# First mixer: gates, tables and triangle moved forward, scores ahead of values, second state rotation on GpSimd

## The diff under test

All of it lies in `first_mixer`, but for the order of its loads.

- Loads and fills: the blocks `q` and `k` are loaded and filled before `v`. The four half fills of `v` move from between the steps that lead to the triangle to behind the attention's exponentials, between the products and updates of levels 5 and 6.
- Gates: the eight small matmuls of `wab` come right behind `qkv0` and `qkv1` and get a copy of their own; gates, cumulated gates and `dec` follow ahead of the roots of q and k.
- Tables: they start before the row parameters have landed (the two sums for lambda are taken out and come later), and their steps are called at other places.
- Triangle and scans: `ssm_of(0)` is opened behind the triangle's mask instead of ahead of it. The second rotation of each of the four scans (two products of 128x512, a difference and a sum of 128x256) is done by GpSimd, with its own tiles. The scan of group 3 stands behind level 5 of the inverse, and all that follows from `y` (gelu, GLU) stands behind it. On TensorE `y_of(2, 3)` stands ahead of `products(6)`, and the GLU ahead of the attention's product with `v`.
- Start: five more short warm matmuls; the first fill waits for each quarter of `hnT` by itself.

The diff, cut to its core:

```diff
@@ first_mixer, TensorE
+            for k in range(KT):
+                ins = mm(B[2][:, 256:264], hnT[:, k, :], col("wab").rearrange("p (k c) -> p k c", k=KT)[:, k, :], k == 0)
+            ins.then_inc(u_done.sem, 1)
             cols_fill("qkv2", 0, B[5][:, 0:256], True)
             cols_fill("qkv2", 1, B[5][:, 0:256], False)
...
-            rows_fill("v0", 0, B[7][:, 0:256], range(4), True)
-            rows_fill("v0", 1, B[7][:, 0:256], (0, 1), False, False)
...
-            rows_fill("v0", 1, B[7][:, 0:256], (2, 3), False)
...
-            rows_fill("v1", 0, B[7][:, 256:512], range(4), False)
...
-            rows_fill("v1", 1, B[7][:, 256:512], range(4), False)
...
-            y_of(2, 3)
+            y_of(1)
             products(4)
             updates(4)
+            pe.wait_ge(att_exp.sem, 1)
+            rows_fill("v0", 0, B[7][:, 0:256], range(4), True)
             products(5)
+            rows_fill("v0", 1, B[7][:, 0:256], range(4), False)
             updates(5)
-            pe.wait_ge(cst_ready.sem, 1)
+            rows_fill("v1", 0, B[7][:, 256:512], range(4), False)
+            y_of(2, 3)
+            products(6)
+            rows_fill("v1", 1, B[7][:, 256:512], range(4), False)
+            updates(6)
+            pe.wait_ge(pd_ready.sem, 1)
+            for hd in range(HEADS):
+                ins = turn(B[0][:, hd * P:(hd + 1) * P], probs0[:, hd, 0, :])
+            ins.then_inc(pT_done.sem, 1)
+            pe.wait_ge(consts_ready.sem, 2)
             pe.wait_ge(*yT_ready(0, 1))
             mm(B[2], two0, row("glb"))
...
-            pe.wait_ge(pd_ready.sem, 1)
-            for hd in range(HEADS):
-                ins = turn(B[0][:, hd * P:(hd + 1) * P], probs0[:, hd, 0, :])
-            ins.then_inc(pT_done.sem, 1)
-            products(6)
+            pe.wait_ge(fill_act.sem, 8)
             pe.wait_ge(pT_ready.sem, 1)
             for hd in range(HEADS):
                 ins = mm(B[1][:, hd * P:(hd + 1) * P], pT0[:, hd, :], vbuf[:, 0, hd * P:(hd + 1) * P])
             ins.then_inc(ao_done.sem, 1)
-            updates(6)
@@ ssm_of(j), VectorE
-                X, E, A, Z = s5b[0], s5b[1 + j % 2], s5b[3], s5b[4]
+                X, E, A, Z = scan0[j % 2], s5b[1 + j % 2], s5b[3], s5b[4]
...
                         V.tensor_tensor_scan(X[:, m, r, :], bc(mag[:, mt:mt + 1], [P, P]), E[:, m, r, :], 0.0,
                                              ALU.mult, ALU.add)
+                V.drain().then_inc(scan_ready.sem, 1)
+                V.tensor_copy(carry[:, :, j:MT:4].rearrange("p r m -> p m r"), X[:, :, :, P - 1])
                 yield
-                fence()
-                V.tensor_copy(carry[:, :, j:MT:4].rearrange("p r m -> p m r"), X[:, :, :, P - 1])
-                V.tensor_tensor(A, X, ph_c, ALU.mult)
-                V.tensor_tensor(Z, X, ph_s, ALU.mult)
-                fence()
-                V.tensor_tensor(E[:, :, 0, :], A[:, :, 0, :], Z[:, :, 1, :], ALU.subtract)
-                V.tensor_tensor(E[:, :, 1, :], A[:, :, 1, :], Z[:, :, 0, :], ALU.add)
-                V.drain().then_inc(s5_ready.sem, 1)
@@ first_mixer, VectorE, from the triangle on
+            step()
+            step()
+            opening = ssm_of(0)
+            next(opening)
+            later(2)
+            next(opening)
+            inverse(1)
+            inverse_turned(1)
             for _ in opening:
                 pass
+            later(3)
...
+            last = ssm_of(3)
+            next(last)
+            later(6)
             dve.wait_ge(att_exp.sem, 1)
...
             inverse(5)
             inverse_turned(5)
+            for _ in last:
+                pass
             dve.wait_ge(att_p1.sem, 1)
...
             V.drain().then_inc(pd_ready.sem, 1)
+            dve.wait_ge(yc_ready.sem, 1)
...
+            V.drain().then_inc(y_arg.sem, 1)
+            inverse_turned(6)
+            dve.wait_ge(*y_tanh(0, 1))
+            V.scalar_tensor_tensor(s5w0, s5w0, 1.0, s5y0, ALU.add, ALU.mult)
+            V.drain().then_inc(yT_ready.sem, 1)
@@ GpSimd
+        def scans_turned(j):
+            X, E = scan0[j % 2], s5b[1 + j % 2]
+            ph_c = bc(phase_c[:, j:MT:4, :][:, :, None, :], [P, 2, 2, P])
+            ph_s = bc(phase_s[:, j:MT:4, :][:, :, None, :], [P, 2, 2, P])
+            pool.wait_ge(scan_ready.sem, j + 1)
+            nc.gpsimd.tensor_tensor(scan_c, X, ph_c, ALU.mult)
+            nc.gpsimd.tensor_tensor(scan_s, X, ph_s, ALU.mult)
+            nc.gpsimd.drain()
+            nc.gpsimd.tensor_tensor(E[:, :, 0, :], scan_c[:, :, 0, :], scan_s[:, :, 1, :], ALU.subtract)
+            nc.gpsimd.tensor_tensor(E[:, :, 1, :], scan_c[:, :, 1, :], scan_s[:, :, 0, :], ALU.add)
+            nc.gpsimd.drain().then_inc(s5_ready.sem, 1)
+
         for m in range(2):
             nc.gpsimd.memset(wmat[:, m, :], 0.0)
         nc.gpsimd.memset(sbd[:, :, :], 0.0)
         nc.gpsimd.drain().then_inc(pool_made.sem, 1)
+        for j in range(4):
+            scans_turned(j)
```

More of the change, by code:

```diff
@@ L481, in _build @@
     permd = keyT[:, 0, 0, :]
+    scan0 = [s5b[0], sel[:, 0:512].rearrange("p (m r t) -> p m r t", m=2, r=2)]
+    scan_c, scan_s = (sel[:, 512 * n:512 * n + 512].rearrange("p (m r t) -> p m r t", m=2, r=2) for n in (1, 2))
     probs0 = uring[:, 0, :].rearrange("p (h m k) -> p h m k", h=HEADS, m=2)
@@ L677, in first_mixer, with cols_fill @@
             B = [bank(n) for n in range(8)]
-            def cols_fill(name, half, o, fresh, js=(0, 1), last=True, turned=None):
+            def cols_fill(name, half, o, fresh, js=(0, 1), last=True, turned=None, piecewise=False):
                 tile, landed, value = first_slot(name, half)
@@ L684, in cols_fill @@
                     for k in range(4):
+                        if piecewise and j == js[0]:
+                            pe.wait_ge(trT_ready.sem, k + 1)
                         ins = mm(o[:, (j - js[0]) * P:(j - js[0] + 1) * P], tile[:, k, j * P:(j + 1) * P],
@@ L769, in first_mixer @@
                 mm(B[7], warm[:, 0:P], warm)
+            for _ in range(WARM_SHORT):
+                mm(B[7][:, 0:P], warm[:, 0:P], warm[:, 0:P])
             pe.wait_ge(x_in[0].sem, 16)
-            pe.wait_ge(diag_ready.sem, 1)
+            pe.wait_ge(consts_ready.sem, 1)
             for half in range(2):
@@ L784, in first_mixer @@
             pe.wait_ge(convm_ready.sem, 1)
-            pe.wait_ge(fill_act.sem, 1)
+            pe.wait_ge(fill_act.sem, 2)
             conv(0, 0, 4, B[6])
-            pe.wait_ge(fill_act.sem, 2)
+            pe.wait_ge(fill_act.sem, 3)
             conv(0, 4, 6, B[7])
[L789 to L793, removed]
             pe.wait_ge(cst_in.sem, 16)
@@ L798, in first_mixer @@
             ins.then_inc(nat_done.sem, 1)
+            mm(B[1], ident, bc(negT[:, None, :], [P, HEADS, P]))
+            pe.wait_ge(*gbc_ready(0, 1))
+            mm(B[3][:, 264:268], tri, gg)
+            for hd in range(HEADS):
+                ins = mm(B[1][:, hd * P:(hd + 1) * P], gbc[:, hd, :], tri, False)
+            ins.then_inc(gcum_done.sem, 1)
             pe.wait_ge(*silu_ready(0, 2))
@@ L819, in first_mixer @@
             ins.then_inc(keyT_done.sem, 1)
-            rows_fill("v1", 0, B[7][:, 256:512], range(4), False)
+            rows_fill("z", 1, B[3][:, 0:256], range(4), False)
             pe.wait_ge(*kb_ready(0, 1))
@@ L841, in first_mixer @@
             ins.then_inc(ti_done.sem, 1)
-            cols_fill("q0", 1, B[6][:, 0:256], False)
-            pe.wait_ge(fill_act.sem, 4)
+            cols_fill("q1", 0, B[6][:, 256:512], False)
+            pe.wait_ge(fill_act.sem, 5)
             products(1)
-            cols_fill("q1", 0, B[6][:, 256:512], False)
+            cols_fill("q1", 1, B[6][:, 256:512], False)
             updates(1)
+            pe.wait_ge(*dec_ready(0, 1))
+            pe.wait_ge(bu0_read.sem, 1)
+            bu_of((1, B[1]), (2, B[0]))
+            cols_fill("k0", 0, B[7][:, 0:256], True)
+            products(2)
+            cols_fill("k0", 1, B[7][:, 0:256], False)
+            updates(2)
+            cols_fill("k1", 0, B[7][:, 256:512], False)
             pe.wait_ge(tables_ready.sem, 1)
-            pe.wait_ge(*ngc_ready(0, 1))
             y_of(0)
+            products(3)
+            cols_fill("k1", 1, B[7][:, 256:512], False)
+            updates(3)
             pe.wait_ge(bu0_read.sem, 2)
             bu_of((3, B[1]))
[L852 to L862, removed]
             pe.wait_ge(fill_act.sem, 6)
@@ L1283, in add_y, with lam_sums @@
             V.tensor_tensor(h[:, t, :], h[:, t, :], yp, ALU.add).then_inc(y_read.sem, 1)
[L1285 to L1291, removed]
+        def lam_sums():
             V.tensor_tensor_reduce(jk, row("lq1"), row("lk1"), 1.0, 0.0, ALU.mult, ALU.add, lsum[:, 0:1])
@@ L1295, in tables, with lam_value @@
             V.drain().then_inc(lam_sum.sem, 1)
+        def lam_value(layer):
+            dve.wait_ge(lam_exp.sem, layer + 1)
```

(160 more changed lines are left out.)

61 lines of the change are left out of this document (24 added, 37 removed).

## What the kernel has to compute

```python
for layer in range(DEPTH):                       # 2
    proj = rms_norm(h, norm1_g) @ w_in           # qkv, z, a, b, u, q, k, v
    o_a = gdn_mixer(qkv, z, a, b)                # conv + silu, gates, inverse of a unit triangular 128x128 per head
    o_b = s5_mixer(u)                            # 1024 complex states: rotate, scan, rotate back, y = C s, gelu, GLU
    o_c = diff_attn_mixer(q, k, v)               # two softmaxes, p0 - lam * p1, times v
    h = h + concat(o_a, o_b, o_c) @ w_out
    q = rms_norm(h, norm2_g) @ wq                # 8 heads, top 16 of 2 x 128 keys, top 16 of 256 sums
    h = h + sum_k gate * gelu(u_tab[e_k] . x) * v_tab[e_k]   # 128 rows of each table for each token
```

## The kernel as it stood

| what | before |
|---|---|
| median of 3 runs | 1597.43 us |
| the profiled execution, its own time | 1598.62 us |
| its span in the profile | 1596.7 us |
| busy: PE, DVE, ACT, POOL | 978.6, 1109.1, 291.5, 992.2 us |
| DMA | 626.50 MB, mean 392 GB/s |

### One profiled run, no edit

The page is one execution under the profiler, slowest core; times in us unless marked ns, Lnnn a source line. Parts: engine busy times, 40 slices in busy tenths (PEclk is TensorE's granted clock), DMA queues, the critical chain, the costliest instruction groups (busy, mean ns, idle before and its releaser), DMA issues.

```text
span 1596.7 us, 17642 instructions
## 1 busy us (share of the span) xinstructions
PE 978.6 (61%) x5838; PEld 551.5 (35%) x5838; DVE 1109.1 (69%) x2868; ACT 291.5 (18%) x830; POOL 992.2 (62%) x1031
## 2 busy tenths in 40 slices
PE   9986795867724368886744347988764433333335
PEld 8875663533400045653420015755250000000001
DVE  5947989784557987786476766778557767576440
ACT  5333421331100042332110013313110000000000
POOL 0003666776666776557657775656767777777773
PEclk9998888987856679998876678998895566666658
DMA  9527999999999999999999999999999999999997
GB/s 376 201 78 257 394 380 419 419 419 419 419 419 420 403 404 419 419 418 409 419 420 419 419 419 419 404 419 347 419 420 419 419 419 420 419 419 419 420 419 307
DMA packets 172322, 626.50 MB, mean 392 GB/s; under 512 B 19140, under 2 KB 19140, under 8 KB 172232
## 3 DMA queue, kind: packets, MB, share of 16 engines
q0 software_dynamic: 147456, 536.94, 83.1%
q1 hardware_dynamic: 24776, 88.45, 14.2%
HBM read 624.26 MB, written 1.05 MB: 392 GB/s over the span
## 4 chain that ended last, share of the span: by engine, by line
DMA 32%; DVE 25%; POOL 15%; PE 13%; issue 8%; DVEq 4%; ACT 2%; SPq 0%; ACTq 0%; POOLq 0%
DMA uring<-in_u_tab,small 25%; PE ps L589 12%; DVE uring L1756 11%; POOL uring L2564 6%; POOL vring L2564 5%; DMA gd<-in_u_tab,small 3%; DMA vring<-in_v_tab,small 2%; POOL gd L2564 1%; POOL wring L2564 1%; DMA uring<-in_v_tab,small 1%; DVE sel L1720 1%; DMA sa<-in_u_tab,small 1%; DVE small L1724 1%; DMA rows<-in_rows 1%; DVE sel L1716 1%
## 5 line engine op out<-in xcount | busy, mean ns | idle before, releaser
L1756 DVE CUSTOM_DVE_ANT_0 uring<-uring,ps 128x1024 f32<-128x1024 f32 x462 | 558.4, 1217 | 285.1 <-DMA uring<-in_u_tab,small 264.2
L2564 POOL DMA_INDIRECT uring<-in_u_tab,small x462 | 454.1, 983 | 391.5 <-DVE small L1756 175.4
L589 PE MATMUL ps<-vring,wmat 128*32 128x512 f32 x1748 | 319.6, 853 | 367.2 <-DMA vring<-in_v_tab,small 317.5
L2564 POOL DMA_INDIRECT vring<-in_v_tab,small x437 | 417.0, 954 | 153.1 <-issue 127.8
L589 PEld LDWEIGHTS ps<-vring,wmat 128*32 128x32 f32 x1748 | 58.1, 137 | 555.5 <-DMA vring<-in_v_tab,small 382.3
L589 PE MATMUL ps<-hnT,wring 128*128 128x128 f32 x1200 | 152.6, 285 | 3.1 <-ACT hn L2070 2.1
L589 PEld LDWEIGHTS ps<-hnT,wring 128*128 128x128 f32 x1200 | 143.3, 198 | 28.6 <-issue 21.4
L589 PE MATMUL ps<-wring,hnT 128*128 128x512 f32 (+1 forms) x200 | 85.4, 574 | 13.6 <-DMA wring<-in_w_blocks 12.1
L2554 ACT ACTIVATE small<-small 128x32 f32<-128x32 f32 x16 | 3.7, 230 | 455.5 <-DVEq L1765 455.5
L589 PE MATMUL ps<-gd 128*128 128x128 f32 (+1 forms) x508 | 73.3, 297 | 15.7 <-ACT gd L2070 14.0
L589 PEld LDWEIGHTS ps<-gd 128*128 128x128 f32 x508 | 66.6, 205 | 32.2 <-ACT gd L2070 17.8
(11 more groups left out here) (434 smaller groups left out, 1515.2 us busy)
## 6 DMA issues: line engine op xcount, KB each, us to landing
wring<-in_w_blocks SPq DMA_DIRECT2D x120, 512.0 KB, 7.1
vring<-in_w_blocks SPq DMA_DIRECT2D x32, 512.0 KB, 9.6
uring<-in_u_tab,small POOLq DMA_INDIRECT x462, 13.5
vring<-in_v_tab,small POOLq DMA_INDIRECT x437, 11.6
wring<-in_cols SPq DMA_DIRECT2D x3, 512.0 KB, 6.6
h<-in_x SPq DMA_DIRECT2D x2, 512.0 KB, 9.2
keysT<-in_keys SPq DMA_DIRECT2D x2, 512.0 KB, 13.4
rows<-in_rows SPq DMA_DIRECT2D x2, 486.0 KB, 10.3
```

Source lines behind the costliest of these rows:

```text
L589: return nc.tensor.matmul(o, a, b, start=start, stop=True, skip_group_check=True)
L1756: V.tensor_tensor_reduce(row_, row_, xp, 1.0, 0.0, ALU.mult, ALU.add, dots[:, j:j + 1]).then_inc(dot_done.sem, 1)
L2564: nc.gpsimd.indirect_dma_start(dst, None, table, bass.IndirectOffsetOnAxis(ap=index, axis=0)).then_inc(done.sem, 16)
```

## Measured

Run time went up by 0.58%.

The changed kernel took 1606.46 us, the median of 8 runs (1603.87 to 1608.70), beside 1596.90 us for the kernel before in as many (1596.12 to 1598.47). The ratio is 1.0058, with a 95% interval of 1.0047 to 1.0069: slower by 0.6%, or 9.6 us between the medians (9.3 by the ratio), where 1597.0 us and no change had been forecast, and outside the range of 1588 to 1604 us. The profiled execution took 1605.35 us with a span of 1603.5 us; the one of before had 1598.62 and 1596.7 us.

A forecast was written before the change was run, and what follows sets the result against it. The first mixer was taken to bound the kernel where the change acts, with VectorE pacing its front; the earlier triangle and lighter queue were offset by a worse order at the end, sum 0: 1597.0 us, range 1588 to 1604.

The forecast's parts named there:

- the loss or gain in the first mixer shifts the whole time: First mixer: the gather stream starts behind it, so ending its chain sooner or later moves the whole time by as much.
- the triangle would start 8 to 9 us sooner, at 41.5: VectorE in the first mixer: gates first and no fill of v in between start the triangle at about 41.5, not 50.1.
- 8.4 us leave VectorE's queue: VectorE in the first mixer: the second rotations cost it 2.1 us each with waits, so 8.4 us go.
- a rival of 1602 us: First mixer: GpSimd may hold VectorE up while it works, giving 1602 us; slower by over 0.2% had chance 0.29.
- level 5 would end at 83 to 84: Inverse in the first mixer: level 5, waiting behind the first fill of v, ends at 83 to 84 us, not 94.2.
- the first fill of v: TensorE ahead of level 5: it waits for the exponentials; four of its matmuls are a third of 2.75 us.
- 15 us lie from level 5 to the end of the product with v: End of the first mixer: scan, GpSimd rotation, y, gelu, GLU and product take 15 us, ending near 98.5.
- The rotation: Last scan's rotation on GpSimd: no row prices it; one to two times VectorE's 2.1, so about 3.5 us.
- the stretch of y, its copy and gelu with the last update between them: Behind the last rotation in the first mixer, ahead of the GLU: about 6 us.
- roots, mix and output projection are the same: Behind the product with v in the first mixer: the rest is the same as before.

## Review

### Why the prediction was wrong

**The main cause** is the order of the work around the last scan. The changed kernel puts the last of the four scans behind level 5 of the inverse, gives its second rotation to GpSimd (4.2 us, 88.42 to 92.63 us; VectorE needs 2.1), and has TensorE wait 4.87 us for it with level 6, the GLU and the product with v all behind. Moving that one scan ahead of level 5, with all else as changed, brought 1599.83 us: the ratio to the kernel before fell from 1.0058 to 1.0024, which is 5.4 us of the 9.3 that the ratio makes. That holds what the lower clock behind the 4.87 us had cost as well, since with the wait that stretch went too.

**The second cause** is TensorE's clock. Between 78 and 116 us the changed kernel has three stretches in which the granted clock falls below 1.00 after TensorE stood idle for some of the time; the kernel before has one. With the scan moved and TensorE kept busy by matmuls of constants in the waits the clock stayed at 1.00 and the kernel took 1598.04 us, 2.7 us less than without them and level with the kernel before (ratio 1.0007, 0.9998 to 1.0016). The trace shows both levels, 1.2 and 2.4 GHz: with the scan moved alone, a fill of eight rows at 106.40 us took 3.62 us where the granted clock was 0.50, and the same fill 1.89 us where it was 1.00. The Trainium skill, TensorE: Matmul & The Clock Gate, What's actually happening, says that the clock is low by default and that activity releases it. The trace agrees: in the changed kernel a stretch of 5 us in which TensorE was busy for 0.27 us was followed by one at 0.66, and after it the clock was back at 1.00.

**Step by step.** That the loss or gain in the first mixer shifts the whole time: right. The first gather moved by 8.1 us (137.56 to 145.68), the time by 9.6.

That the triangle would start 8 to 9 us sooner, at 41.5: right, it was 41.0.

That 8.4 us leave VectorE's queue: true as a count and worth nothing, since GpSimd held VectorE up by as much. A copy of 128x4 took 1.29 us beside GpSimd instead of 0.17, an instruction of 128x256 with both operands in SBUF 0.94 to 0.98 us instead of 0.42, and the four products of the probabilities 3.15 us instead of 1.13. VectorE worked without a gap up to the maximum of the scores, which the exponentials and level 5 wait for: it began at 73.50 us with the rotations on GpSimd and at 73.70 with all of them back on VectorE, and level 5 ended at 86.85 and at 87.09. Put into the kernel before by themselves, the rotations on GpSimd made it slower by 3.8 us (ratio 1.0023, 1.0014 to 1.0033). I had named this hold-up as a rival of 1602 us and not put it into the sum.

That level 5 would end at 83 to 84: 86.85 was measured, 3.3 us behind the middle of that. About 1.0 us is a row misread: I priced the first fill of v at a third of a row of 2.75 us with a count of 12, so at 0.9 us, but the fill has a count of 8 in the trace and takes 1.89 us at full clock. About 1.8 us are the clock: behind the wait of 2.10 us for the exponentials the fill and the product of level 5 took 2.55 and 1.92 us, and from the start of that fill to the end of level 5 it was 8.8 us, against 7.0 with TensorE kept busy.

That 15 us lie from level 5 to the end of the product with v: this is the step that failed, together with the one before it. It was 18.0 us (86.85 to 104.82). The chain itself, scan, rotation on GpSimd, y, gelu, GLU, product, was named as it is; two terms of its sum were too small. The rotation took 4.2 us for 3.5. And the stretch of y, its copy and gelu with the last update between them, put at about 6 us, took 8.4 (92.73 to 101.11): the matmuls of y and of level 6 behind the wait ran at the lower clock (1.68 and 2.08 us for 1.07 and 1.16), and ScalarE's tanh for the gelu stood behind the turned probabilities, so that it began at 100.07 us although its argument was done at 96.5. With the scan moved and no lower clock there, the same stretch was 6.8 us. The product ended at 104.8 and not at 98.5.

That roots, mix and output projection are the same: the work is. The time was not, with 21.0 us for 19.3 from the product to the first residual sum, with the clock at 0.71 in the stretch from 108 to 113 us.

The three misses, 3.3, 3.0 and 1.6 us, make up the 8.1. The largest part of them, about 1.8, 1.5 and 1.6 us (an estimate from the rows above), has one root: I read durations from rows at full clock and had no term for what new idle stretches do to the matmuls behind them. The rest is the fill that was misread (1.0), the slower rotation (0.7), the tanh that stood behind other work, and about half a us ahead of level 5 that no row was found for.

**What stays open.** The gain of the front, 7.4 us at level 5, is not in the time even with both causes taken away. With the scan moved and TensorE kept busy, 11.4 us (87.95 to 99.38) lie from level 5 to the end of the product with v; before it was 4.1, because y, gelu and GLU now come after level 5. That is read from the traces; putting them back ahead of it was not tried. Nor was the kernel with both the last scan moved and the rotations back on VectorE, so how far the two gains, 5.4 and 2.4 to 3.4 us, add up is open.

### What to carry to other kernels

- Work that is moved out of the way of a chain has to be followed to where it lands. Here a scan that had slack at 78 us was put behind level 5, where TensorE's fixed order made everything wait for it. Ahead of a wait in a strict queue, ask what stands behind it that doesn't need what is waited for.
- Work taken from a queue that bounds can come back as hold-up. Two rotations, 4.2 us, left VectorE's full queue ahead of the maximum of the scores, and it came 0.2 us sooner, because VectorE's instructions beside GpSimd's got longer by as much. Before giving work to GpSimd, list what VectorE does at the same time with both operands in SBUF. And where the result is waited for, the slower engine's own time counts in full: 4.2 us for 2.1.
- When an order leaves TensorE new idle stretches, price the matmuls behind them at the lower clock. And when a duration is read off a row, compare its count: the program's four matmuls were a count of eight.

### What the runs showed of the hardware

- GpSimd takes 1.26 us for a product of 128x512 with two operands in SBUF, VectorE 0.69: a ratio of 1.8. The Trainium skill, GPSIMD Engine Reference, Elementwise — side-by-side cycle accounting, gives 1.96 for a longer operation; the trace agrees in size.
- A copy of 128x4 on VectorE lasts as long as the GpSimd product that starts with it: 1.29 us beside 1.26, where it takes 0.17 alone. VectorE's products with one operand in PSUM weren't lengthened (`L1838`, 0.68 us, at 79.14 us while GpSimd worked). The hold-up goes the other way too: a VectorE product of 128x512 with both operands in SBUF began at 66.52 us and took its usual 0.68, and GpSimd's product that began at 66.54 took 1.79 us instead of 1.26. The Trainium skill, SBUF — State Buffer, Who interferes with whom, says that copies can contend with GpSimd and instructions with two SBUF inputs do, that one with at most one SBUF input mostly doesn't, and that who comes second is blocked for the whole instruction of the other; the rows agree in direction and roughly in size.
- The changed kernel's 8 runs spread over 4.8 us (1603.87 to 1608.70), those of the kernel before over 2.4 beside them, and over 3.4 and 3.8 in the sets of 21 and 15 runs. The clock's low stretches fell in different places in each order tried; that they cause any of the spread was not tested.
